# An eight-core decoder trunk: the edge chunk goes second in its tile, and some first tiles are transposed by transfers

### What does this kernel compute?

```python
for i in range(4):
    j = i // 2
    h = rmsnorm(x, mix_pre_g[i])
    if i % 2 == 0:   # gMLP: u, v = gelu(h @ w_in); v = layernorm(v); per chunk of 128 positions and group of 256
                     # columns sv = tril(w_s) @ v + b_s; (u * sv) @ w_out; u and v have 2048 columns each
        m = mixer_a(h, a_w_in[j], a_ln_g[j], a_ln_b[j], a_w_s[j], a_b_s[j], a_w_out[j])
    else:            # pooling: p = h @ w_in; trailing mean over 2, 4, 8 or 16 positions minus p, by group;
                     # then w_grp, scale and w_out
        m = mixer_b(h, b_w_in[j], b_w_grp[j], b_scale[j], b_w_out[j])
    x = x + rmsnorm(m, mix_post_g[i])
    h = rmsnorm(x, ffn_pre_g[i])
    f = (silu(h @ w_gate[i]) * (h @ w_up[i])) @ w_down[i]      # hidden width 2816
    x = x + rmsnorm(f, ffn_post_g[i])
```

### Which lines change?

Before, an edge chunk's 16 rows were projected with the contraction spread over four row groups of PSUM (every fourth k in one), which VectorE copied and added up. Now each group holds all k of one quarter of the 1024 columns, and VectorE copies the four quarters beside each other; in the pooling pass the edge chunk is projected like any other. In A and F tiles the edge chunk's turn comes second (`posts`). In the second gMLP pass its four V blocks go into four row groups of one bank. The first tiles of the passes behind a gMLP or FFN pass are transposed by transfers: the passes with index 1, 4 and 5; what prepares them is done in the first `nch - 2` turns of a last gMLP tile.

```diff
--- before.py
+++ after.py
@@ -61,11 +61,18 @@
             self.posts = list(range(NCHUNK))
 
             self.lead = 2 if chunks[0] == EDGE else 1
+        elif EDGE in chunks:
+
+            self.posts = chunks[:1] + [EDGE] + chunks[1:-1]
         self.nch = len(chunks)
         self.ahead = HEAD if self.kind == "B" else self.nch
         self.n = sum(width(c) for c in chunks)
         self.whole = sum(c != EDGE for c in chunks)
         self.prev = self.next = None
+
+    def col(self, k):
+
+        return self.chunks.index(self.posts[k])
 
     def rows(self, k):
 
@@ -316,7 +323,9 @@
     def by_dma(t, k):
 
 
-        return t.prev is not None and (t.pidx > 0 or t.prev.i >= 1)
+        if t.kind == "B" or (t.prev is None and (t.pidx == 0 or PASSES[t.pidx - 1][0] == "B")):
+            return False
+        return t.pidx > 0 or t.i >= 2
 
 
     tr_of, n_pe, n_dma = {}, 0, [0, 0]
@@ -344,9 +353,15 @@
             return between(ci, t.nch - 1, t.next.nch) if ci < t.nch - 1 else []
         return between(ci, t.nch, t.next.ahead)
 
+    def last_sides(t, ci):
+
+        if by_dma(t.next, 0):
+            return between(ci, t.nch - 2, t.next.nch) if ci < t.nch - 2 else []
+        return between(ci, t.nch, t.next.nch)
+
     def early(t):
 
-        return t.prev is not None and by_dma(t.next, 0)
+        return t.prev is not None and not t.last and by_dma(t.next, 0)
 
     def norm_slots(t):
 
@@ -371,7 +386,7 @@
         return out
 
 
-    edge_of = {p: n for n, p in enumerate(p for p, (t, k, c) in enumerate(post_list) if c == EDGE)}
+    edge_of = {p: n for n, p in enumerate(p for p, (t, k, c) in enumerate(post_list) if c == EDGE and t.kind != "B")}
 
     place = {}
     rot = {"b": 0, "t": 0}
@@ -423,14 +438,11 @@
             n = width(post_list[p][2])
             if p in edge_of:
                 b = pair(("m", p), [(d_sum, edge_of[p] + 1)])
-                for k0 in range(0, nk, 4):
-                    if by is not None:
-                        e.wait_ge(by, first + min(k0 + 4, nk))
-                    for hf in range(2):
-                        for k in range(k0, min(k0 + 4, nk)):
-                            r = 32 * (k % 4)
-                            i = e.matmul(bank(b + hf)[r:r + n], lhsT=lhs(k), rhs=rhs(k, hf), start=k < 4,
-                                         stop=k >= nk - 4)
+                for k in range(nk):
+                    for g in range(4):
+                        c0 = (g % 2) * 256
+                        i = e.matmul(bank(b, 256)[32 * g:32 * g + n], lhsT=lhs(k), rhs=rhs(k, g // 2)[:, c0:c0 + 256],
+                                     start=k == 0, stop=k == nk - 1)
                 i.then_inc(p_proj, 1)
                 return
             b = pair(("m", p), [(d_tmp, p + 1)])
@@ -445,8 +457,8 @@
             if ci == 0 and t.i == 0:
                 for q in range(4):
                     e.wait_ge(m_wo[q], 16 * (t.layer // 2 + 1))
-            n = width(t.chunks[ci])
-            project(t.q0 + ci, lambda k: U[:, k * T + ci * 128:k * T + ci * 128 + n], 16,
+            n, c0 = width(t.posts[ci]), t.col(ci) * 128
+            project(t.q0 + ci, lambda k: U[:, k * T + c0:k * T + c0 + n], 16,
                     lambda k, hf: WO[:, k * D + hf * 512:k * D + hf * 512 + 512],
                     d_u if ci == 0 else None, t.k * 16)
 
@@ -467,6 +479,20 @@
                 i = e.matmul(bank(b)[0:n], lhsT=h[:, k * T + ci * 128:k * T + ci * 128 + n],
                              rhs=WV[vb][:, k * 512:k * 512 + 512], start=k == 0, stop=k == KC - 1)
             i.then_inc(p_v, 1)
+
+        def v_edge(t, nv, ci):
+
+            h, n = hbuf(t), t.rows(ci)
+            nv += t.ac0 * 4
+            b = single(("v", nv), a_v, nv + 4)
+            for vb in range(4):
+                place["v", nv + vb] = b
+            for k in range(KC):
+                for vb in range(4):
+                    i = e.matmul(bank(b)[32 * vb:32 * vb + n], lhsT=h[:, k * T + ci * 128:k * T + ci * 128 + n],
+                                 rhs=WV[vb][:, k * 512:k * 512 + 512], start=k == 0, stop=k == KC - 1)
+                    if k == KC - 1:
+                        i.then_inc(p_v, 1)
 
         def tile_a(t):
             j, n, h, nn = t.layer // 2, t.n, hbuf(t), t.next.nch
@@ -485,7 +511,10 @@
                         e.wait_ge(*in_place(t.q0 + ci))
                     if t.i == 0 and ci == 0:
                         e.wait_ge(m_wv[vb], 16 * (j + 1))
-                    v_block(t, nv, ci, vb)
+                    if t.rows(ci) == 128:
+                        v_block(t, nv, ci, vb)
+                    elif vb == 0:
+                        v_edge(t, nv, ci)
             if t.prev is not None:
                 for ci in range(t.prev.nch):
                     out_a(t.prev, ci)
@@ -517,7 +546,7 @@
                         transposes(t.next.q0 + k)
             if t.last:
                 for ci in range(t.nch):
-                    for k in between(ci, t.nch, nn):
+                    for k in last_sides(t, ci):
                         transposes(t.next.q0 + k)
                     out_a(t, ci)
 
@@ -544,8 +573,8 @@
                 if ci == 0 and t.i == 0:
                     for q in range(6):
                         e.wait_ge(m_dn[q], 16 * (l + 1))
-                w = width(t.chunks[ci])
-                project(t.q0 + ci, lambda k: G[:, k * T + ci * 128:k * T + ci * 128 + w], NJ,
+                w, c0 = width(t.posts[ci]), t.col(ci) * 128
+                project(t.q0 + ci, lambda k: G[:, k * T + c0:k * T + c0 + w], NJ,
                         lambda k, hf: DN[:, k * D + hf * 512:k * D + hf * 512 + 512],
                         d_g if ci == 0 else None, t.k * NJ)
                 if t.last and t.next is not None:
@@ -688,7 +717,8 @@
         def v_block(t, nv, ci, vb):
             n = t.rows(ci)
             e.wait_ge(p_v, t.ac0 * 4 + nv + 1)
-            e.activation(out=V[ci][0:n, vb * 512:vb * 512 + 512], in_=bank(place["v", t.ac0 * 4 + nv])[0:n], func=AF.Gelu,
+            r = 0 if n == 128 else 32 * vb
+            e.activation(out=V[ci][0:n, vb * 512:vb * 512 + 512], in_=bank(place["v", t.ac0 * 4 + nv])[r:r + n], func=AF.Gelu,
                          accum_out=LN[0:n, ci * 4 + vb:ci * 4 + vb + 1]).then_inc(a_v, 1)
             if vb == 3:
                 e.wait_ge(a_v, t.ac0 * 4 + nv + 1)
@@ -860,10 +890,9 @@
             m = bank(place["m", p], 1024)
             if p in edge_of:
                 e.wait_ge(p_proj, p + 1)
-                step(e.tensor_copy(out=TMP[0:n], in_=m[0:n]))
-                for r in (32, 64):
-                    step(e.tensor_tensor(out=TMP[0:n], in0=m[r:r + n], in1=TMP[0:n], op=ALU.add))
-                e.tensor_tensor(out=TMP[0:n], in0=m[96:96 + n], in1=TMP[0:n], op=ALU.add).then_inc(d_sum, 1)
+                for g in range(4):
+                    i = e.tensor_copy(out=TMP[0:n, g * 256:(g + 1) * 256], in_=m[32 * g:32 * g + n, 0:256])
+                i.then_inc(d_sum, 1)
                 m = TMP
             e.wait_ge(a_sqm, p + 1)
             e.tensor_tensor(out=TMP[0:n], in0=m[0:n], in1=GPOST[0:n],
@@ -1244,8 +1273,12 @@
             if not by_dma(t, k):
                 return
             e.wait_ge(d_h, q + 1)
-            if t.kind == "A":
+            if t.kind == "A" and t.prev is None:
+                e.wait_ge(p_up, sum(s.kind == "F" and s.pidx < t.pidx for s in tiles) * NJ)
+            elif t.kind == "A":
                 e.wait_ge(p_u, (t.k - 1) * 16)
+            elif t.prev is None:
+                e.wait_ge(p_u, sum(s.kind == "A" and s.pidx < t.pidx for s in tiles) * 16)
             else:
                 e.wait_ge(p_up, t.k * NJ)
             e.dma_start_transpose(out=h_view(t, k), in_=HB[q % 2][0:t.rows(k)]).then_inc(m_tr[q % 2], 16)
@@ -1254,7 +1287,8 @@
             nn = t.next.nch
             for k in range(2):
                 pre(t.next.q0 + k)
-                transposes(t.next.q0 + k)
+                if not t.last:
+                    transposes(t.next.q0 + k)
             if t.pidx == 0 and t.i == 0:
                 load_gpost(0)
             if t.prev is not None:
```

### What does the profiler show before the change?

How to read it: one execution, slowest core, us unless ns; L and a number is a source line. 1 busy time by engine, 2 the same in 40 slices (tenths; PEclk the granted TensorE clock), 3 DMA queues, 4 the chain that set the end, 5 groups by cost and what they waited for, 6 DMA issues and landing times.

```text
span 5794.3 us, 87682 instructions; the slowest of 8 cores (5776.4 to 5794.3 us)
## 1 busy us (share of the span) xinstructions
PE 5669.1 (98%) x30030; PEld 2789.9 (48%) x30030; DVE 2483.3 (43%) x5531; ACT 1695.3 (29%) x3032; POOL 76.2 (1%) x107
## 2 busy tenths in 40 slices
PE   7999999999999999999999999999999999999998
PEld 3445544445545544445544455444455455444454
DVE  4656543333336533333355665433333455333333
ACT  4344421111226421111244344211121363111121
POOL 0000000000000000000000000000000000000000
PEclk9999999999999999999999999999999999999999
DMA  8333483122146633112652224812222467211221
GB/s 155 88 87 85 101 152 86 55 59 78 45 108 178 167 79 88 54 56 77 124 115 81 86 84 103 169 57 59 66 66 78 117 178 156 83 55 55 70 63 44
DMA packets 335344, 536.71 MB, mean 93 GB/s; under 512 B 190608, under 2 KB 191376, under 8 KB 334400
## 3 DMA queue, kind: packets, MB, share of 16 engines
q1 hardware_dynamic: 282704, 427.71, 25.0%
q0 software_dynamic: 52208, 103.39, 11.5%
HBM read 455.72 MB, written 134.74 MB: 102 GB/s over the span
## 4 chain that ended last, share of the span: by engine, by line
PE 94%; DVE 3%; issue 1%; DMA 1%; ACT 0%; DVEq 0%; another core or an unknown queue 0%; ACTq 0%; SPq 0%; POOL 0%; POOLq 0%
PE ps L538 42%; PE ps L441 32%; PE ps L467 8%; PE ps L500 7%; PE ps L584 4%; PE ps L508 1%; PE ps L600 1%; PE ps L418 1%; DVE TMP L869 0%; DVE TMP L865 0%; DVE MSA L963 0%; ACT JUNK L669 0%; DMA WV<-w_av 0%; DMA BIASE<-a_b_sE 0%; DMA XR<-x_in 0%
## 5 line engine op out<-in xcount | busy, mean ns | idle before, releaser
L538 PE MATMUL ps<-H,GU 128*128 128x512 bf16 (+2 forms) x12672 | 2459.1, 357 | 29.1 <-DVE G L1014 15.1
L538 PEld LDWEIGHTS ps<-H,GU 128*128 128x128 bf16 x12672 | 1241.2, 98 | 1243.6 <-issue 43.9
L441 PE MATMUL ps<-DN,G 128*128 128x512 bf16 x5632 | 1226.9, 380 | 13.0 <-DMA DN<-w_dn 7.3
L1014 DVE TENSOR_TENSOR G<-ps,SG 128x512 bf16<-128x512 f32 (+2 forms) x792 | 499.7, 633 | 1557.4 <-PE ps L538 1556.2
L742 ACT ACTIVATE SG<-ps 128x512 f32<-128x512 f32 (+2 forms) x792 | 436.2, 551 | 1852.4 <-PE ps L538 1809.5
L441 PEld LDWEIGHTS ps<-DN,G 128*128 128x128 bf16 x5632 | 551.4, 98 | 679.0 <-issue 21.0
L669 ACT ACTIVATE JUNK<-ps 128x1024 bf16<-128x1024 f32 x256 | 262.2, 1024 | 1469.8 <-PE ps L441 1469.7
L869 DVE TENSOR_TENSOR TMP<-ps,GPOST 128x1024 f32<-128x1024 f32 x256 | 313.1, 1223 | 744.5 <-ACT JUNK L669 744.4
L500 PE MATMUL ps<-H,WU 128*128 128x512 bf16 (+2 forms) x2304 | 485.8, 358 | 12.6 <-DVE BIASE L943 8.5
L467 PE MATMUL ps<-WV,H 128*128 128x512 bf16 (+1 forms) x2112 | 466.3, 383 | 15.0 <-DMA WV<-w_av 7.7
L441 PE MATMUL ps<-WO,U 128*128 128x512 bf16 x2048 | 445.6, 379 | 0.0
(11 more groups left out here) (102 smaller groups left out, 2433.5 us busy)
## 6 DMA issues: line engine op xcount, KB each, us to landing
XP<-xs SPq DMA_DIRECT2D x169, 512.0 KB, 3.7
xs<-XR SPq DMA_DIRECT2D x160, 512.0 KB, 3.1
XR<-xs SPq DMA_DIRECT2D x160, 512.0 KB, 4.4
GU<-w_gu POOLq DMA_DIRECT2D x44, 1024.0 KB, 25.3
XB<-xs SPq DMA_DIRECT2D x55, 512.0 KB, 5.2
xs<-XB SPq DMA_DIRECT2D x49, 512.0 KB, 3.0
DN<-w_dn POOLq DMA_DIRECT2D x20, 1024.0 KB, 57.3
XR<-x_in SPq DMA_DIRECT2D x32, 512.0 KB, 5.1
```

What stands on the lines that cost most here:

```text
L441: i = e.matmul(bank(b + hf)[0:n], lhsT=lhs(k), rhs=rhs(k, hf), start=k == 0, stop=k == nk - 1)
L538: i = e.matmul(bank(b + hf, n), lhsT=GU[jp][:, c0:c0 + 128], rhs=h[:, k * T:k * T + n], start=k == 0, stop=k == KC - 1)
L1014: e.tensor_tensor(out=G[:, j * T:j * T + n], in0=bank(place["gu", g] + 1, n), in1=SG[g % 2][:, 0:n], op=ALU.mult).then_inc(d_g, 1)
```

### How fast was the old version?

| | |
|---|---|
| median of 3 runs | 5797.1 us (5794.32 to 5810.65) |
| the profiled execution, its span | 5795.81 us, 5794.3 us |
| cores' spans, granted clock | 5776.4 to 5794.3 us, 0.993 to 0.995 |
| busy: PE, PEld, DVE, ACT | 98%, 48%, 43%, 29% |
| chain that ended last, by engine | PE 94%, DVE 3%, issue 1%, DMA 1% |
| TensorE's transposes, L418, 128 wide | 720 matmuls, 55.6 us |
| DMA share, 752 to 780 us (first gMLP to FFN) | 1.04 |
| DMA share, 3612 to 3680 us (second gMLP to FFN) | 0.93 |

### What was expected?

The prediction took TensorE to bound the kernel, with stalls where its stream breaks at edge chunks. Gains of 36 us less about 5 us for edge matmuls left 31 to 32 us net, giving 5765 us, range 5750 to 5785.

### Faster or slower?

The edit cost 1.2% of the run time.

The changed kernel is slower: its time is 1.0123 of the kernel before's (95% interval 1.0097 to 1.0149), with 5870.71 and 5873.19 us against 5794.32 to 5817.08 us. Some executions of every kernel run with four or more cores at a lower granted clock; the times given leave these out, and as the profiled execution of the changed kernel has it on cores 0 to 3, its readings are from core 5 (span 5868.1 us, clock 0.986), beside the same core before (5787.8 us, 0.993).

A forecast was written before the change was run, and what follows sets the result against it.

The forecast's parts named there:

- Transposes moved off TensorE: First tiles: TensorE's twelve transposes give back about 0.44 us each, 3.5 us together at the two gMLP-to-FFN boundaries.
- the slack ahead of the down weights: After the first FFN tile at gMLP-to-FFN boundaries: TensorE waits for down weights anyway, 7.3 us in all.
- The way to slower: gMLP-to-FFN boundaries: last two transposes late beyond the slack, plus edge issue cost and serial pooling edges, 5820 us; slower 0.05.
- The edge chunk projected second in the seventh FFN tile: First FFN pass, behind the seventh tile: projecting the edge second returns the 6.9 us lost by 352 matmuls.
- The kernel's end: After the last full projection: 8 of 19.3 us gained, only one full chunk's square, product, root and store remaining.
- The edge chunk's V products in four groups abreast: Edge's V blocks, 7.1 us before, run four row groups abreast: 5 us gained.
- Twice as many half-wide edge matmuls: Edge projections: if issue limits them, 1 to 2 us cost per edge, about 5 us in six.
- The FFN to gMLP boundary: Between FFN pass and second gMLP pass: 3 us gained, with its transposes.
- The boundaries around pooling: Two pooling-to-FFN boundaries gain 3 us each, net of a serial edge projection; FFN to pooling gains 3.5 us.

### Why was the prediction wrong?

The forecast was 5765 us (5750 to 5785); measured were about 5872 us. The main cause is that the first tiles behind a gMLP or FFN pass were transposed by transfers while the next pass's weights were in flight. Such a transfer, which landed in 4.6 us (median) and at most 9.6 us before, took 19.8 to 32.8 us there: seven of the twelve on core 5, while the five that had no weight load beside them took 3.1 to 4.8 us. With the transposes alone put back on TensorE the kernel took 5775.3 to 5783.4 us in five executions and 5798.5 in a sixth; with the transfers alone added to the kernel before it took 5889.6 us; with the weight loads behind gMLP passes held until the transfers had landed, these took 3.1 to 6.0 us on core 5 and the kernel 5815.4 us. On core 5 the DMA share was 1.00 to 1.02 at both boundaries behind gMLP passes in the changed kernel, and 0.95 to 1.03 before. The Trainium skill, "DMA: Bandwidth & Descriptors", section "Queues, rings and completion order", says that each DMA engine takes turns among its queues a packet at a time. The fall in landing time once the weights' queue was quiet agrees with it; whether turn-taking or the engines' load as such makes the transfers late, no run here separates.

- **Transposes moved off TensorE, 0.44 us a chunk gained (5 us in all, 3.5 of it at the gMLP-to-FFN boundaries).** This is the step that failed. It priced what left TensorE and put the transfers at nothing, unless late by more than the slack ahead of the down weights. The gain was about the right size: TensorE's transposing matmuls fell from 55.6 to 48.7 us. The transfers were not free: on core 5 the two gMLP-to-FFN boundaries lost 44 and 41 us and FFN to gMLP 15, of which some 8 came by the transfers.
- **The way to slower, transfers late behind a full queue, 5820 us, with a chance of 0.05.** The mechanism was the right one and both numbers were too low. It counted one lateness, of the last two transfers. There are two in a chain: HB, the normed input that waits to be transposed, has two buffers, so VectorE's norm of the fourth chunk waits for the second transfer (20.8 us), and VectorE's closing work on the projected chunks, which comes behind it in order, holds PSUM (TensorE stood 16.7 us); only behind the first chunk's closing work are the last two issued, and TensorE stood 32.1 us. The slack ahead of the down weights was the 5.7 us that TensorE had waited for them on core 5, small beside either stand; and as their load starts when the last projection ends, the first stand moves it too. The doubled issue cost of the edge chunk, which the forecast added here, didn't come. The warning had been in the forecast's own evidence: a DMA share of 0.93 to 1.04 and a 512 KB read that took 13.5 us.
- **The edge chunk projected second in the seventh FFN tile, 6.9 us gained.** Held: 7.1 us (on core 5 the changed kernel was 41.9 us behind at the second FFN tile's projection and 34.8 us behind at the eighth's).
- **The kernel's end, 8 us gained.** Held: 8.0 us on core 5 (88.3 us behind at the last pass's first projection, 80.3 at the end), as the last thing is one full chunk's closing work.
- **The edge chunk's V products in four groups abreast, 5 us gained.** Held: 7.1 us on TensorE became 1.9, and the second gMLP pass, from the projection of its first tile to that of its eighth, fell from 547.7 to 542.5 us.
- **Twice as many half-wide edge matmuls, a cost of 5 us.** No cost: 88 of them span 2.58 us, about 26 ns apart, where the 44 had spanned 2.76.
- **The FFN to gMLP boundary, 3 us gained.** Missed apart from the transfers too: with these undone, the stretch from the eighth FFN tile to the second gMLP tile took 230.1 us (mean of eight cores) against 223.1 before, 7.0 us lost. In it stands a new 6.3 us wait for banks that hold the bias sums, which the next full projection needs early when the edge chunk comes second; the edge chunk's place was not undone alone.
- **The boundaries around pooling, 3 + 3 + 3.5 us gained.** Given in part. Without the transfers the two stretches from an FFN pass's eighth tile over pooling to the next pass's first projection took 461.8 and 465.6 us (means of eight cores), before 464.7 and 469.1: 6.4 of 9.5 us, though the edge chunk's projections in the pooling passes, one after another now, take TensorE 8.9 us in all where they had taken 2.1 to 2.5. On core 7 it was 0.4 us in both together, and there the trace shows why: the stalls for VectorE's sums are gone, but weights came next behind them. Over the whole kernel TensorE's waits for down weights rose on that core from 2.9 to 17.9 us (on core 5 from 5.7 to 18.5), and those for gate and up weights came to 5.0.

Together, the edge chunk's part was forecast to give some 25 us. With the transposes back on TensorE the spans were 14.8 us shorter on average of the eight cores in the profiled executions (28.3 on core 5, 9.1 on core 7, none on core 6) and 10.5 us over all executions, with a ratio of 0.9987 (0.9969 to 1.0004) for the slowest core: not shown to be faster. How much of the rest is weights and how much the bias banks on every core was not separated.

### What carries over to other kernels?

Before work is moved to a transfer, read what the queues do in that very stretch: a landing time measured in a quiet tile is no price for a boundary at which the next weights come in. Count how often its lateness can occur in a row, too: a ring of two buffers puts the transfer into an in-order engine's stream, and everything behind it there, here the freeing of PSUM, becomes late with it. Look at the order of issue as well: the first transfer went out 6 us ahead of the weights and landed in 3.1 us, the second stood behind another load that waits for VectorE, went out some 4 us behind the weights and took 21.6; issuing both ahead of them was not tried. And where weights land just behind a stall, taking the stall away uncovers the weights: the gain is the distance between the two, not the stall.

### What was not expected of the hardware?

- With weight loads in flight the transposing transfers went from 4.6 us (median) to 19.8 to 32.8 us on core 5, more than the 512 KB row transfers beside them, which move twice the bytes: between 3583 and 3735 us XR<-xs took 11.6 us and H<-HB 22.9 us (medians). Even the issue took long: two DMA_TRANSPOSE held the issuing queue 13.8 and 14.8 us where 1.26 us is the median, so stores and loads behind them were late as well.
- Column groups of TensorE took half-wide matmuls at 26 ns apart without loss: 88 of 256 columns in 2.58 us were no slower than 44 of 512 columns in 2.76, some 55 ns apart. Single matmuls of 512 columns follow one another at 216 ns here; a quarter of that is 54, and half of this 27. By that estimate the columns set the pace in the four groups, and not the issue of the matmuls.
- After a stand of 16.7 us, 32 matmuls of 512 columns took 9.32 us instead of 7.08, the first of them 0.43 us apart where 0.22 is usual: the 1.2 GHz level, with a granted clock of 0.59 over 3690 to 3730 us. Behind the next stand, of 32.1 us, the first FFN tile's 352 matmuls took 78.15 us instead of 75.97.
